# Key block 0 of the value products: three passes over 128 rows replaced by one pass over three 32-row bands, in both attention layers

### What does this kernel compute?

```python
def fox_core(q, k, v, fq, fk, mask):
    decay = jnp.swapaxes(fq, 1, 2)[:, :, :, None] - jnp.swapaxes(fk, 1, 2)[:, :, None, :]
    logits = jnp.einsum('bqhd,bkhd->bhqk', q, k).astype(jnp.float32) * (A_HEAD_DIM ** -0.5) + decay
    logits = jnp.where(mask, logits, NEG)
    p = jax.nn.softmax(logits, axis=-1).astype(v.dtype)
    return jnp.einsum('bhqk,bkhd->bqhd', p, v)

def mla_core(q_nope, q_rope, k_nope, k_rope, v, mask):
    logits = (jnp.einsum('bqhn,bkhn->bhqk', q_nope, k_nope)
              + jnp.einsum('bqhr,bkr->bhqk', q_rope, k_rope)).astype(jnp.float32) * MLA_SCALE
    if mask is not None:
        logits = jnp.where(mask, logits, NEG)
    p = jax.nn.softmax(logits, axis=-1).astype(v.dtype)
    return jnp.einsum('bhqk,bkhv->bqhv', p, v)
```

### Which lines change?

The three pieces of block 0's product stand on 96 rows of one operand pair. The rescaling writes the 16 meta columns three times, into columns 16 to 31, 48 to 63 and 80 to 95 of the row; the turn of block 0 takes these 96 columns only. In `pT_hi` band 2 (rows 64 to 95) is then overwritten with the low part by a separate VectorE subtraction, and the large subtraction leaves block 0 out. In `value_hi` bands 0 and 2 get the rounded meta values and band 1 their low part; ScalarE writes block 0 in three instructions of 32 rows, and the low part comes from VectorE (in the fox layer it was GpSimd's before). The mla layer's lines follow; the fox layer is changed in the same way.

```diff
+META_ROWS, THIRDS = slice(KEY_META - 16, P), slice(0, 96)
+QUARTER = [slice(32 * n, 32 * n + 32) for n in range(4)]
+
+def meta_columns(row, first, n):
+    return row[:, 32 * first:32 * (first + n)].rearrange("p (a b) -> p a b", b=32)[:, :, 16:32]
...
             def turn_probs(h, i, groups):          # PE
                 n = 8 * h + i
                 pe.wait_ge(probs_ready, n + 1)
-                if n == 1:
-                    pe.wait_ge(zeroed, 1)
...
-                        last = pe.transpose(PT[b][:, P * s:P * s + P], probs[n % 2][:, P * k:P * k + P], ident[:, :])
+                        if k:
+                            last = pe.transpose(PT[b][:, P * s:P * s + P], probs[n % 2][:, P * k:P * k + P], ident[:, :])
+                        else:
+                            pe.transpose(PT[b][THIRDS, 0:P], probs[n % 2][:, THIRDS], ident[:, :])
...
             def values(h, j):                      # PE
-                three_pass(pe, O[:, 0:2 * P], [(value_hi[:, k, cols], value_lo[:, k, cols], pT_hi[:, k, :], pT_lo[:, k, :])
-                                               for k in range(last - 1)], stop=False)
+                pe.matmul(O[:, 0:2 * P], value_hi[THIRDS, 0, cols], pT_hi[THIRDS, 0, :], start=True, stop=False)
+                if j:
+                    three_pass(pe, O[:, 0:2 * P], [(value_hi[:, k, cols], value_lo[:, k, cols], pT_hi[:, k, :], pT_lo[:, k, :])
+                                                   for k in range(1, last - 1)], start=False, stop=False)
...
             def value_block(p, t):                 # ACT
-                act.activation(value_hi[:, t, :], PJ[b][:, 0:2 * DH], ACT.Copy).then_inc(proj_rounded, 1)
+                if t:
+                    act.activation(value_hi[:, t, :], PJ[b][:, 0:2 * DH], ACT.Copy).then_inc(proj_rounded, 1)
+                else:
+                    for part in (QUARTER[0], QUARTER[2]):
+                        act.activation(value_hi[part, 0, :], PJ[b][META_ROWS, 0:2 * DH], ACT.Copy)
+                    act.activation(value_hi[META_ROWS, 0, :], PJ[b][META_ROWS, 0:2 * DH], ACT.Copy).then_inc(proj_rounded, 1)
...
             def value_block(p, t):                 # DVE
-                dve.tensor_tensor(value_lo[:, t, :], PJ[b][:, 0:2 * DH], value_hi[:, t, :].bitcast(F32), ALU.subtract).then_inc(proj_free[b], 1)
+                if t:
+                    dve.tensor_tensor(value_lo[:, t, :], PJ[b][:, 0:2 * DH], value_hi[:, t, :].bitcast(F32), ALU.subtract).then_inc(proj_free[b], 1)
+                    return
+                dve.tensor_tensor(value_hi[QUARTER[1], 0, :], PJ[b][META_ROWS, 0:2 * DH], value_hi[META_ROWS, 0, :].bitcast(F32),
+                                  ALU.subtract).then_inc(proj_free[b], 1)
...
             def rescale(h, i):                     # DVE
+                if n == 1:
+                    dve.wait_ge(zeroed, 1)
...
-                row = probs[n % 2][:, first:first + used]
+                copies, meta = meta_columns(probs[n % 2], 0, 3), meta_columns(probs[n % 2], 3, 1)
+                dve.tensor_scalar(copies, meta.to_broadcast([P, 3, 16]), row_inv[:, n % 4:n % 4 + 1], None, ALU.mult)
+                row = probs[n % 2][:, P:first + used]
                 dve.tensor_scalar(row, row, row_inv[:, n % 4:n % 4 + 1], None, ALU.mult).then_inc(probs_ready, 1)
...
             def turn_probs(h, i, groups):          # DVE
-                    dve.tensor_tensor(pT_lo[:, k:k + n, cols], PT[b][:, 0:P * n].rearrange("p (a b) -> p a b", b=P),
+                    if g == 0:
+                        meta = pT_hi[QUARTER[2], 0, cols]
+                        dve.tensor_tensor(meta, PT[b][QUARTER[2], 0:P], meta.bitcast(F32), ALU.subtract)
+                        k, n = 1, n - 1
+                    dve.tensor_tensor(pT_lo[:, k:k + n, cols], PT[b][:, P * (g == 0):P * (g == 0) + P * n].rearrange("p (a b) -> p a b", b=P),
                                       pT_hi[:, k:k + n, cols].bitcast(F32), ALU.subtract).then_inc(turn_free[b], 1)
```

More of the change, by code:

```diff
@@ L722, in turn_probs @@
                     for s, k in enumerate(blocks):
-                        last = pe.transpose(PT[b][:, P * s:P * s + P], rows[n % 3][:, P * k:P * k + P], ident[:, :])
+                        if k:
+                            last = pe.transpose(PT[b][:, P * s:P * s + P], rows[n % 3][:, P * k:P * k + P], ident[:, :])
+                        else:
+                            pe.transpose(PT[b][THIRDS, 0:P], rows[n % 3][:, THIRDS], ident[:, :])
                     last.then_inc(turn_full[b], 1)
@@ L879, in value_block @@
                 act.wait_ge(proj_full[b], nth + 1)
-                act.activation(value_hi[:, t, :], PJ[b][:, 0:2 * DH], ACT.Copy, scale=rms_rows[:, t:t + 1]).then_inc(value_rounded, 1)
+                if t:
+                    act.activation(value_hi[:, t, :], PJ[b][:, 0:2 * DH], ACT.Copy, scale=rms_rows[:, t:t + 1]).then_inc(value_rounded, 1)
+                else:
+                    for part in (QUARTER[0], QUARTER[2]):
+                        act.activation(value_hi[part, 0, :], PJ[b][META_ROWS, 0:2 * DH], ACT.Copy, scale=rms_rows[META_ROWS, 0:1])
+                    act.activation(value_hi[META_ROWS, 0, :], PJ[b][META_ROWS, 0:2 * DH], ACT.Copy, scale=rms_rows[META_ROWS, 0:1]).then_inc(value_rounded, 1)
             def split_keys(h):
@@ L1119, in value_block @@
                 dst = value_32[t % RING] if t else value_first
+                if t == 0:
+                    dve.scalar_tensor_tensor(out=value_hi[QUARTER[1], 0, :], in0=PJ[b][META_ROWS, 0:2 * DH], scalar=rms_rows[META_ROWS, 0:1],
+                                             in1=value_hi[META_ROWS, 0, :].bitcast(F32), op0=ALU.mult, op1=ALU.subtract).then_inc(value_split, 1)
                 if p == 0:
@@ L1155, in rescale @@
                 dve.wait_ge(inv_done, n + 1)
-                row = rows[n % 3][:, first:first + used]
+                copies, meta = meta_columns(rows[n % 3], 0, 3), meta_columns(rows[n % 3], 3, 1)
+                dve.tensor_scalar(copies, meta.to_broadcast([P, 3, 16]), row_inv[:, n % 4:n % 4 + 1], None, ALU.mult)
+                row = rows[n % 3][:, P:first + used]
                 dve.tensor_scalar(row, row, row_inv[:, n % 4:n % 4 + 1], None, ALU.mult).then_inc(probs_ready, 1)
@@ L1416, in low_values @@
                 v = value_order.at[("V", p, t)]
-                pool.wait_ge(value_taken, v + 1)
-                src = value_32[t % RING] if t else value_first
-                pool.tensor_tensor(value_lo[:, t, :], src[:, :], value_hi[:, t, :].bitcast(F32), ALU.subtract).then_inc(value_split, 1)
+                if t:
+                    pool.wait_ge(value_taken, v + 1)
+                    pool.tensor_tensor(value_lo[:, t, :], value_32[t % RING][:, :], value_hi[:, t, :].bitcast(F32), ALU.subtract).then_inc(value_split, 1)
             def split_mix(fb):
@@ L3054, in _ @@
             load_rope(1)
-            split_gate(1)
             pool.wait_ge(s_turn_full, 3)
             pool.memset(probs[1][:, 0:KEY_META], 0.0).then_inc(zeroed, 1)
+            split_gate(1)
             for h in range(1, HEADS):
```

### Where does the old version spend its time?

How to read it: one execution, slowest core, us unless ns; L and a number is a source line. 1 busy time by engine, 2 the same in 40 slices (tenths; PEclk the granted TensorE clock), 3 DMA queues, 4 the chain that set the end, 5 groups by cost and what they waited for, 6 DMA issues and landing times. The chain is left out here.

```text
span 1309.3 us, 21542 instructions
## 1 busy us (share of the span) xinstructions
PE 1276.4 (97%) x8582; PEld 1239.5 (95%) x8582; DVE 707.1 (54%) x1386; ACT 441.8 (34%) x866; POOL 504.2 (39%) x543
## 2 busy tenths in 40 slices
PE   8999999999999999999999999899999999999997
PEld 8999999999999999989999999789999999998997
DVE  7457463456345443565334388456666666567145
ACT  7324232223222222343114332234443444336211
POOL 0344433525172426153665756412121222137422
PEclk9999999999999999999999999999999999999998
DMA  7231222222131211033423138912212211114412
GB/s 249 70 111 46 80 69 81 74 61 78 53 98 49 86 58 61 26 154 125 169 73 115 53 87 281 279 27 68 59 31 66 76 51 47 51 57 167 166 53 84
DMA packets 55507, 120.66 MB, mean 92 GB/s; under 512 B 12512, under 2 KB 30432, under 8 KB 55152
## 3 DMA queue, kind: packets, MB, share of 16 engines
q1 hardware_dynamic: 52400, 109.88, 25.6%
q0 software_dynamic: 2432, 8.78, 2.5%
q10 hardware_dynamic: 576, 0.63, 0.1%
HBM read 80.57 MB, written 35.89 MB: 89 GB/s over the span
## 5 line engine op out<-in xcount | busy, mean ns | idle before, releaser
L85 PE MATMUL psum<-act,fox_slot_hi 128*128 128x358 f32 (+1 forms) x552 | 183.4, 332 | 2.3 <-DVE act L1057 2.3
L86 PE MATMUL psum<-act,fox_slot_hi 128*128 128x358 f32 (+1 forms) x552 | 180.1, 326 | 0.0
L87 PE MATMUL psum<-act,fox_slot_lo 128*128 128x358 f32 (+1 forms) x552 | 180.0, 326 | 0.0
L1398 POOL TENSOR_SCALAR fox_rows<-fox_f_keys,fox_f_query 128x144 f32<-128x144 f32 (+3 forms) x64 | 51.4, 802 | 185.6 <-PE psum L723 182.4
L85 PEld LDWEIGHTS psum<-act,fox_slot_hi 128*128 128x128 f32 x552 | 104.2, 189 | 3.2 <-issue 3.0
L86 PEld LDWEIGHTS psum<-act,fox_slot_hi 128*128 128x128 f32 x552 | 104.2, 189 | 0.0
L87 PEld LDWEIGHTS psum<-act,fox_slot_lo 128*128 128x128 f32 x552 | 104.1, 189 | 0.0
L912 ACT ACTIVATE fox_rows<-fox_rows,fox_neg_max 128x144 f32<-128x144 f32 (+3 forms) x64 | 50.6, 791 | 103.2 <-DVE fox_neg_max L1147 102.3
L934 ACT ACTIVATE fox_pT_hi<-psum 128x512 fp32r<-128x512 f32 (+3 forms) x112 | 52.3, 504 | 92.9 <-PE psum L723 92.7
L85 PE MATMUL psum<-fox_slot_hi,act 128*128 128x256 f32 (+1 forms) x288 | 81.1, 282 | 0.0
L87 PE MATMUL psum<-fox_slot_hi,act 128*128 128x256 f32 (+1 forms) x288 | 81.0, 281 | 0.0
(11 more groups left out here) (417 smaller groups left out, 3937.2 us busy)
## 6 DMA issues: line engine op xcount, KB each, us to landing
out<-fox_key SPq DMA_DIRECT2D x8, 536.0 KB, 2.7
mix_resid<-in_xT SPq DMA_DIRECT2D x8, 536.0 KB, 3.9
resid_b<-mix_resid SPq DMA_DIRECT2D x8, 536.0 KB, 2.9
q_nope<-mla_nope SPq DMA_DIRECT2D x8, 536.0 KB, 4.9
mla_query<-q_nope SPq DMA_DIRECT2D x8, 536.0 KB, 3.9
mla_end_y<-resid_b SPq DMA_DIRECT2D x8, 536.0 KB, 5.9
fox_f_keys<-f_cum SPq DMA_DIRECT2D x8, 520.0 KB, 4.4
fox_stage<-in_fox_wg SPq DMA_DIRECT2D x8, 512.0 KB, 3.7
```

What stands on the lines that cost most here:

```text
L85: pe.matmul(out, lh, rh, start=start and k == 0, stop=False)
L86: pe.matmul(out, lh, rl, start=False, stop=False)
L87: last = pe.matmul(out, ll, rh, start=False, stop=stop and k == n - 1)
L1398: chain(pool.tensor_scalar(row[:, KEY_META:KEY_META + live], f_keys[h % 2][:, 0:live], 1.0, f_query[:, i + 1, h:h + 1], ALU.mult, ALU.add))
```

### What were the times without the change?

| what | value |
|---|---|
| median of 3 runs | 1310.39 us (1308.98 to 1311.98) |
| profiled execution: span | 1309.3 us (the profiled execution has no time of its own beside its span) |
| PE (TensorE) busy | 1276.4 us, 97% |
| DVE (VectorE) busy | 707.1 us, 54% |
| ACT (ScalarE) busy | 441.8 us, 34% |
| POOL (GpSimd) busy | 504.2 us, 39% |
| fox heads, 90 to 250 us: PE, DVE busy | 159.16, 83.02 of 160 us |
| mla heads, 870 to 1040 us: PE, DVE busy | 166.83, 110.16 of 170 us |
| mla heads, 1040 to 1210 us: PE, DVE busy | 165.59, 112.84 of 170 us |
| granted TensorE clock in these stages | 1.00 |
| shortest `mla_pT_lo` subtraction (128x128) | 279 ns |
| `mla_value_hi` rounding (128x256) on ACT | 384 ns (median of 36) |
| DVE reciprocal of 128x1 | 160 ns |
| DVE rescaling of 128x528 and of 128x656 | 0.49 and 0.60 us |

### What was predicted before the run?

TensorE was taken to bound the heads; 1310.4 us less 15.0 for the removed passes plus 3 for longer waits gave 1298.4 us, between 1294.5 and 1303.5.

### What happened to the run time?

The edit cost 0.61% of the run time.

The changed kernel takes 1319.12 us (median of 4 runs, 1318.29 to 1320.86) against 1309.68 us before (4 runs); the ratio is 1.0061, interval 1.0046 to 1.0076. It is 0.6% slower, where 0.9% faster was forecast. The profiled execution spans 1317.3 us, against 1309.3 us before.

The account below looks back on a forecast made before the run.

Parts of the forecast that it names:

- TensorE bounds the heads: Fox and mla heads: TensorE busy 159 of 160 us and 166 of 170 us, VectorE at 52% and 65%.
- a pass costs 0.117 us: Block 0's value products: 128 passes of 256 columns go, at 0.117 us each, saving 15.0 us.
- Almost one for one: In the heads, work taken off TensorE should come out of the kernel's time nearly in full.
- The size of VectorE's new work, 37 us: Over 128 row tiles, 0.14 us more each for subtractions and about 0.16 us for copied rescaling, less some 0.01 us.
- some 3 us come back: TensorE's 11 recorded turn-bank waits and about as many new ones each grow by 0.15 us, losing some 3 us.
- VectorE's mean share, 65% rising to some 72%: In the mla heads VectorE's busy share rises this far, so it was held not to be the bound.
- below 1 us: ScalarE's three 384 ns instructions in place of one, eight times in all, lie behind a second bank: under 1 us.
- The way named to the other side: All 128 row tiles pass 0.15 us of longer subtraction to TensorE, 19 us, giving 1314 us; slower by over 0.2%: chance 0.03.

### Why was the prediction wrong?

The main cause: the two small instructions that the change adds on VectorE for each of 128 row tiles, the 128x48 multiply that makes the copies and the 32x128 subtraction of the band, cost 25.1 us in the heads, the two attention stretches of the kernel (843.3 us with them, 818.2 with both left out; 1.4 us of it is a lower granted clock in one place), while the removed passes are worth 13.6 us. The shorter large subtraction and what else differs gave back another 3.4 us, and 25.1 - 13.6 - 3.4 is the loss of 8.1 us.

- That TensorE bounds the heads, and that a pass costs 0.117 us: right. Between paired matmuls of the two traces the removed passes give exactly 15.0 us, and a kernel with nothing changed but the passes has heads 13.6 us shorter. A pass over 96 rows starts 0.12 us ahead of the next one, as one over 128 rows does, so the rows left out save nothing and cost nothing.
- "Almost one for one": right only while VectorE's work stays as it was. With VectorE's work as in the changed kernel, putting the passes back costs 8.6 us (10.0 with the clock taken out), not 15.0. At the last turn of an mla head TensorE already waited 0.47 us before the change, and two passes fewer only make that wait longer.
- The size of VectorE's new work, 37 us: too small. It is busy 50.1 us more in the heads and 60.1 us more in all. In added durations the subtractions took 20.0 us more, where 18 were expected, and the rescalings with their copies 43.9, where 19 were. The subtraction was priced right (279 ns expected, 289 measured). The copied multiply was priced like a 128x1 reciprocal, 160 ns; its shortest instance took 250, its mean was 329 ns in fox and 292 in mla. And with the rescaling split in two, VectorE lost more time to GpSimd, as told below.
- The step that failed is what this work costs in time: "some 3 us come back". I took the 7.4 us in 11 waits for a turn bank (the PSUM bank that the turned probabilities go to) as the only places where VectorE can hold TensorE, and let them and as many new ones grow by 0.15 us. With the passes gone alone the heads take 821.6 us and in the changed kernel 843.3, so 21.7 us came back, and not 3. The waits for the low parts of turned rows became 36 with 18.8 us; the 8 known ones in mla grew by 0.36 us each and not 0.15, 25 were not in the trace before, and waits for rescaled fox rows went from 0.9 to 2.9 us. A place without a recorded wait is not a place without a chain: its slack may only be a little larger than nothing, and 25 such places had less of it than the change took.
- VectorE's mean share, 65% rising to some 72%, was no argument. It was 70% in the changed mla heads (240.2 of 342.6 us), and each us of added VectorE work still cost 0.4 us of time. The last turn of an mla head shows how: VectorE is busy from the row maximum to the turn but for 0.29 us. That its work comes in such closed rows at the other turns too is not shown.
- The three-part rounding of value block 0, "below 1 us": too small as well. TensorE's waits for value block 0's low part are 3.0 us in 3 in mla, and the distances between matmuls there grew by 2.3 us; they stay when the two VectorE instructions are left out.
- The way named to the other side, every row tile passing 0.15 us on to TensorE, 19 us in all, gave 1314 us. In its sum it was near what happened: 25.1 us over 128 row tiles are 0.20 us for each, though it named the subtraction alone, and the copies cost nearly as much. It was held for unlikely because only 11 waits were recorded before.

### What carries over to other kernels?

An instruction added on an engine that is busy 60% of the time is not free. In this kernel it cost about 0.4 of its duration each time it ran, so price it so to begin with, and count the places where the bound engine's slack towards that engine may be smaller than the added time, not the waits that the trace records. Small instructions cost nearly what larger ones do (289 ns for 32x128, as for 128x128), so the exchange made here, one matmul pass of 0.117 us against two VectorE instructions of 0.25 to 0.33 us for each row tile, lost. Moving the added multiply behind the rescaling, where nobody waits for its result, did not help: in an engine that takes its work in order, what stands behind it is late.

### What did the runs show of the hardware?

Splitting one VectorE multiply from SBUF to SBUF in two made it lose more time to GpSimd. In fox the 128x896 rescaling took 1780 ns in the mean (four of eight 672 ns, four 2865 to 2941), in the kernel before the 128x912 one 833 ns. The timeline of the changed kernel, VectorE, and GpSimd in the last row:

```profile
114.16 0.25 DVE L1179 TENSOR_SCALAR fox_rows<-fox_rows,fox_row_inv 128x48 f32<-128x48 f32 x1
114.32 2.88 DVE L1181 TENSOR_SCALAR fox_rows<-fox_rows,fox_row_inv 128x896 f32<-128x896 f32 x1
...
114.32 2.40 POOL L1412 TENSOR_TENSOR fox_slot_lo<-fox_stage,fox_slot_hi 128x1024 fp32r<-128x1024 f32 x1
```

GpSimd's subtraction begins 8 ns ahead of the second multiply, and that multiply ends at 117.20, 0.48 us after the subtraction; undisturbed, one of this size takes 0.67 us. Summed over all rescalings and copies, the time above the shortest of the same shape is 10.7 us before and 24.5 us after; it is 8.5 to 10.7 us in the four kernels with one rescaling a row tile and 24.5 to 26.5 us in the three with copies. The Trainium skill's page SBUF — State Buffer, section "Who interferes with whom", says that a VectorE instruction in a 2-port mode, which such a multiply can enter, and a GpSimd instruction take turns at the port pair that they share: whoever comes first has it for the whole instruction, and the other blocks fully. This trace agrees in the main: the multiply ends long after its own time, though 0.48 us behind the subtraction and not its full 0.67. How much of the copies' cost is this and how much their own 250 ns was not separated.

The Trainium skill's page VectorE: DVE Perf Modes, section "The TRN2 errata", puts a fixed cost on each instruction with its source in SBUF. Its table (58 + FD/Accel cycles at 0.96 GHz, FD the columns, Accel taken as 2 and as 1) gives an estimate of 85 to 110 ns for 48 columns, and with the fixed term of about 150 cycles that the section sets against the 58, one of 181 to 206 ns. The trace shows 250 ns at the least, so the measurement decides.
